# Scatter of a mixture-of-experts layer on 64 array rows, two row groups

### What is the reference?

```python
def grouped_moe(x, w_router, router_bias, w_gate, w_up, w_down):
    ...
    gates = jnp.sum(jax.nn.one_hot(idx, N_EXPERTS, dtype=jnp.float32) * w[..., None], axis=1)
    y = jnp.zeros((B * S, D), jnp.float32)
    for e in range(N_EXPERTS):
        h = jax.nn.silu(xt @ w_gate[e]) * (xt @ w_up[e])
        y = y + gates[:, e:e + 1] * (h @ w_down[e])
    return y.reshape(B, S, D).astype(x.dtype)
...
x = layer_norm(ALPHA * x + ffn, ln_g[layer, 1], ln_b[layer, 1])
```

### Which lines change?

The gate matrix is written once for each token tile, with the slots twice side by side (128 columns instead of 256 with zeros in between). It is transposed once for each token tile, two transposes instead of four, and the copy to `scatT` has 256 columns instead of 512. The scatter matmul of column half h reads rows 64h to 64h+63 of `scatT` and of `y_sb` alone. The number of scatter matmuls and their columns stay as they were.

```diff
--- before.py
+++ after.py
@@ -146,7 +146,7 @@
 
 
 
-C_IDENT, C_ALPHA, C_RANK, C_ONES, C_IOTA, C_EARLIER, C_WIDTH = 0, 128, 256, 384, 512, 832, 848
+C_IDENT, C_ALPHA, C_RANK, C_ONES, C_IOTA, C_EARLIER, C_WIDTH = 0, 128, 256, 384, 512, 640, 656
 
 M_CUM, M_REST, M_FLIP, M_WIDTH = 0, 512, 768, 896
 
@@ -170,9 +170,7 @@
     c[:, C_ONES:C_ONES + P] = 1.0
     slots = np.arange(SLOTS)
     c[:, C_IOTA:C_IOTA + SLOTS] = slots
-    c[:, C_IOTA + SLOTS:C_IOTA + 5 * SLOTS] = -NONE
     c[:, C_IOTA + SLOTS:C_IOTA + 2 * SLOTS] = slots
-    c[:, C_IOTA + 4 * SLOTS:C_IOTA + 5 * SLOTS] = slots
     c[:, C_EARLIER:C_EARLIER + 16] = (np.arange(4)[None, :] < np.arange(4)[:, None]).reshape(1, 16)
     mix[:, M_FLIP:M_FLIP + P] = s + t == P - 1
     keep = np.concatenate([same & (s <= t), same & (s > t)], 1).astype(np.int32)
@@ -225,7 +223,7 @@
         rank_tri = consts[:, C_RANK:C_RANK + P]
         ones = consts[:, C_ONES:C_ONES + P]
         iota_slots = consts[:, C_IOTA:C_IOTA + SLOTS]
-        iota_halves = consts[:, C_IOTA + SLOTS:C_IOTA + 5 * SLOTS]
+        iota_twice = consts[:, C_IOTA:C_IOTA + 2 * SLOTS]
         earlier = consts[:, C_EARLIER:C_EARLIER + 16]
         mix_consts = sb("mix_consts_sb", [P, M_WIDTH + 2 * P])
         gla_norm_w, diff_norm_w = mix_consts[:, M_WIDTH:M_WIDTH + P], mix_consts[:, M_WIDTH + P:M_WIDTH + 2 * P]
@@ -302,8 +300,8 @@
         w_lr = w_lr_parts[:, 1]
 
         xg, xgT = arena[:, 0:512], arena[:, 512:1024].rearrange("p (j n) -> p j n", j=4)
-        scatT = arena[:, 1024:1536].rearrange("p (t h n) -> p t h n", t=NT, h=2)
-        scat = arena[:, 1536:2048].rearrange("p (t h n) -> p t h n", t=NT, h=2)
+        scatT = arena[:, 1024:1280].rearrange("p (t n) -> p t n", t=NT)
+        scat = arena[:, 1536:1792].rearrange("p (t n) -> p t n", t=NT)
         pick = arena[:, 2048:2176].rearrange("p (t n) -> p t n", t=NT)
         rank_r = arena[:, 2176:2336].rearrange("p (t r e) -> p t r e", t=NT, r=ROUNDS + 1)
         gate_r = arena[:, 2336:2496].rearrange("p (t r e) -> p t r e", t=NT, r=ROUNDS + 1)
@@ -850,9 +848,7 @@
                 transpose_gathered(m + 1)
                 pe.wait_ge(scat_ready, n + 1)
                 for t in range(NT):
-                    for h in range(2):
-                        at = (2 * t + h) * P
-                        last = transpose(bank[5][:, at:at + P], scat[:, t, h, :])
+                    last = transpose(bank[5][:, P * t:P * (t + 1)], scat[:, t, :])
                 last.then_inc(scatT_psum, 1)
                 pe.wait_ge(hT_ready, n + 1)
                 stream(bank[6], hT, layer, unit0 + 8, turns0, layer_turn)
@@ -860,7 +856,8 @@
                 pe.wait_ge(scatT_ready, n + 2)
                 for t in range(NT):
                     for h in range(2):
-                        last = mm(acc[t][h][:, :], scatT[:, t, h, :], y_sb, start=False, stop=True, skip_group_check=True)
+                        rows = slice(SLOTS * h, SLOTS * (h + 1))
+                        last = mm(acc[t][h][:, :], scatT[rows, t, :], y_sb[rows, :], start=False, stop=True, skip_group_check=True)
                     last.then_inc(scattered, 1)
 
             def route_and_run(layer, first_turn):
@@ -1104,7 +1101,7 @@
                         copy_gathered(m + 1)
                         act.wait_ge(scatT_psum, n + 2)
                         act.wait_ge(scattered, NT * n + 1)
-                        copy(scatT.rearrange("p t h n -> p (t h n)"), bank[5][:, :]).then_inc(scatT_ready, 1)
+                        copy(scatT.rearrange("p t n -> p (t n)"), bank[5][:, 0:NT * P]).then_inc(scatT_ready, 1)
 
                 expert_rounds(act, more, first_turn, body)
                 return more * TURNS + TURNS
@@ -1436,7 +1433,7 @@
                         make_pick(k + 1)
                         dve.wait_ge(scatT_psum, n + 1)
                         for t in range(NT):
-                            last = v.tensor_scalar(scat[:, t, :, :].rearrange("p h n -> p (h n)"), iota_halves,
+                            last = v.tensor_scalar(scat[:, t, :], iota_twice,
                                                    rank_flat[:, t, bass.ds(k, 1)], gate_flat[:, t, bass.ds(k, 1)], ALU.is_equal, ALU.mult)
                         last.then_inc(scat_ready, 1)
                         dve.wait_ge(silu_ready, n + 2)
```

### What does the profiler show before the change?

The page is one execution under the profiler, slowest core; times in us unless marked ns, Lnnn a source line. Parts: engine busy times, 40 slices in busy tenths (PEclk is TensorE's granted clock), DMA queues, the critical chain, the costliest instruction groups (busy, mean ns, idle before and its releaser), DMA issues.

```text
span 1165.3 us, 13476 instructions
## 1 busy us (share of the span) xinstructions
PE 1092.0 (94%) x5198; PEld 482.9 (41%) x5198; DVE 264.1 (23%) x567; ACT 156.5 (13%) x262; POOL 11.4 (1%) x26
## 2 busy tenths in 40 slices
PE   5999989999999999999999789999999999999996
PEld 4998663333333333333333453333333333333332
DVE  3665842111111111111111641111111111111114
ACT  4635511000100010001001110000000100010001
POOL 1000000000000000000000000000000000000000
PEclk9999979999999999999999979999999999999998
DMA  9846685999999999999999999999999999999993
GB/s 290 272 135 252 222 337 186 385 409 408 410 410 409 409 410 410 409 410 410 410 409 403 409 353 330 405 409 409 409 409 409 410 410 409 410 410 410 410 410 156
DMA packets 123697, 430.67 MB, mean 370 GB/s; under 512 B 7997, under 2 KB 21613, under 8 KB 123666
## 3 DMA queue, kind: packets, MB, share of 16 engines
q1 hardware_dynamic: 121970, 424.42, 93.2%
q0 software_dynamic: 1696, 5.85, 1.4%
HBM read 429.18 MB, written 1.06 MB: 369 GB/s over the span
## 4 chain that ended last, share of the span: by engine, by line
PE 88%; DVE 7%; ACT 3%; issue 1%; DMA 1%; DVEq 0%; POOL 0%; SPq 0%; POOLq 0%
PE bank L830 57%; PE bank L863 10%; PE bank L812 5%; PE bank L541 4%; PE bank L560 2%; PE bank L562 2%; PE bank L561 2%; DVE xT L1451 2%; ACT arena L939 2%; PE bank L876 1%; PE bank L555 1%; DVE slot_r L1142 1%; DMA ring<-w_in_dram 1%; DVE small L1331 1%; DVE x_sb L1337 1%
## 5 line engine op out<-in xcount | busy, mean ns | idle before, releaser
L830 PE MATMUL bank<-ring,arena 128*64 128x512 f32 x2048 | 446.5, 594 | 2.1 <-DVE arena L1422 2.1
L830 PEld LDWEIGHTS bank<-ring,arena 128*64 128x64 f32 x2048 | 144.2, 137 | 299.5 <-issue 299.5
L830 PE MATMUL bank<-ring,xT 128*64 128x512 f32 x1024 | 226.8, 595 | 0.0
L863 PE MATMUL bank<-xT,arena 128*128 128x512 f32 x256 | 118.4, 605 | 28.7 <-DVE xT L1451 28.7
L1445 DVE TENSOR_TENSOR xT<-xT,bank 128x512 f32<-128x512 f32 x32 | 22.0, 688 | 524.9 <-PE bank L830 524.9
L830 PEld LDWEIGHTS bank<-ring,xT 128*64 128x64 f32 x1024 | 70.7, 137 | 133.3 <-issue 133.3
L863 PEld LDWEIGHTS bank<-xT,arena 128*128 128x128 f32 x256 | 46.0, 189 | 102.8 <-DVE xT L1451 56.9
L939 ACT ACTIVATE arena<-bank 128x512 f32<-128x512 f32 (+1 forms) x67 | 39.8, 594 | 303.0 <-PE bank L812 262.5
L1103 ACT ACTIVATE xT<-bank 128x512 f32<-128x512 f32 x32 | 19.1, 597 | 431.2 <-PE bank L830 431.1
L1451 DVE COPY xT<-bank 128x512 f32<-128x512 f32 x32 | 22.1, 692 | 220.0 <-PE bank L830 220.0
L812 PE MATMUL bank<-x_sb,arena 128*64 128x512 f32 x272 | 64.2, 593 | 0.7 <-DVE arena L1398 0.7
(11 more groups left out here) (187 smaller groups left out, 625.5 us busy)
## 6 DMA issues: line engine op xcount, KB each, us to landing
ring<-w_gate_dram SPq DMA_DIRECT2D x128, 1024.0 KB, 18.2
ring<-w_up_dram SPq DMA_DIRECT2D x128, 1024.0 KB, 18.3
ring<-w_down_dram SPq DMA_DIRECT2D x128, 1024.0 KB, 18.4
ring<-w_in_dram SPq DMA_DIRECT2D x12, 1024.0 KB, 11.0
ring<-w_out_mix_dram SPq DMA_DIRECT2D x4, 1024.0 KB, 4.9
ln_par<-ln_g_dram POOLq DMA_DIRECT2D x4, 512.0 KB, 6.7
ln_par<-ln_b_dram POOLq DMA_DIRECT2D x4, 512.0 KB, 7.6
x_sb<-x_dram SPq DMA_DIRECT2D x2, 512.0 KB, 4.1
```

The source lines that it names most:

```text
L830: last = mm(dst[SLOTS * h:SLOTS * (h + 1), :], lhs[:, k % 4, SLOTS * (k // 4):SLOTS * (k // 4 + 1)], ring[:, slot, D * kk + HALF * h:D * k ...
L863: last = mm(acc[t][h][:, :], scatT[:, t, h, :], y_sb, start=False, stop=True, skip_group_check=True)
```

### What were the times without the change?

| | before |
|---|---|
| time, median of 3 runs (lowest to highest) | 1167.13 us (1165.65 to 1168.86) |
| profiled execution, span | 1165.3 us |
| TensorE busy | 1092.0 us, 94% |
| VectorE busy | 264.1 us, 23% |
| ScalarE busy | 156.5 us, 13% |
| DMA | 430.67 MB, mean 370 GB/s |
| scatter matmuls (L863) | 118.4 us busy, 256 passes, 605 ns mean |
| scatter's gate matrix (L1439) | 0.73 us an expert |

### What happened to the run time?

Change in run time: -0.48%.

The changed kernel takes 1161.48 us (median of 20 runs, 1156.0 to 1166.99) against 1167.18 us before (20 runs, 1165.65 to 1172.68). The ratio is 0.9952 with a 95% interval of 0.9938 to 0.9965: faster by 5.7 us, or 0.5%, and less than the 15.6 us of the forecast. The profiled execution of the changed kernel has a span of 1157.9 us against 1165.3 before, 7.4 us less. A launch takes about 1.8 us more than its span (1159.79 us for this one, and of the kernel before, 1167.13 us with a span of 1165.3 us in one of its runs), so spans are compared with spans.

The account below looks back on a forecast made before the run. TensorE and the weight transfers were both taken as close limits. From 1167.1 us, 8.3 (layer 0's end and earlier buffers), 6.3 (layer 1's end) and about 1 (second expert) made 15.6 us: 1151.5 us, range 1146 to 1161.

Parts of the forecast that it names:

- what the end of each layer is worth: End of layers 0 and 1: 6.3 us each, 4.4 from an earlier last stream and 1.9 from the last scatter.
- 64-row passes in two row groups overlap in pairs: Scatter of each expert: falls from 3.70 to about 2.0 us; with two transposes fewer, 1.9 us saved an expert.
- most of this would become waits for weights: Expert rounds: TensorE's 29.0 us an expert is close to the loads' 30.7 us, so most savings turn into waits.
- the last scatter of a layer gives its 1.9 us: End of each layer: the shorter last scatter brings the end forward by 1.9 us.
- the last stream could end 4.4 us earlier against the transfers: End of layer 1: last stream ends a quarter stream after the last landing, at 1146.3 instead of 1150.7 us.
- layer 0 would end 6.3 us sooner: End of layer 0: earlier by about the same 6.3 us as the end of layer 1.
- the transfers' idle time at the start of layer 1 would take up whatever layer 0 gave: Start of layer 1: 8.5 us lost by slow transfers over 40 us are enough to absorb 8.3 us.
- buffers freed earlier in the first experts would move the transfers by 2 us more: First experts of layer 1: buffers released some 2 us earlier, so the transfers end that much earlier.
- the second expert by 1: Second expert of a layer: about 1 us more.
- the two terms of layer 1: Layer 1: buffers released earlier, some 2 us and about 1 for the second expert; and its end, 6.3 us.
- a clock lowered by the new waits: Expert rounds: half-height passes and new waits lower the granted clock, about 1195 us; chance of slower 0.02.
- the two row groups run one after the other: Scatter: no overlap, only the transposes' 6 us of TensorE time remain, about 1161 us; no chance of its own given.

Follow-up runs that it names:

- second trace of the changed kernel: Changed kernel run again without any edit: 1161.3 us against 1168.66 us for the kernel before on the same chip, ratio 0.9941; its profiled execution took 1164.09 us.

### Why was the prediction wrong: the worth of a layer's end?

The measured outcome is 5.7 us (0.5%) faster, and its main cause is that after the change the transfers of the weights set the pace of the expert rounds. The change saves 1.94 us of TensorE time for each of 32 experts, and most of it turns into waits for weights. With a quarter of each weight load left out in both kernels (but for the first four experts) the same change is worth 54.7 us (1166.3 to 1111.7 us). With full loads, and another 43 us of TensorE work taken out of the changed kernel (its scatter passes cut from 512 to 32 columns), the time moves only from 1161.3 to 1159.8 us. The forecast had this mechanism. It said 1151.5 us, range 1146 to 1161, and the time came out at 1161.5. The step that failed is what the end of each layer is worth: 6.3 us were counted at each of the two (1.9 for the shorter last scatter and 4.4 for the last stream), and 2.8 and 2.1 us were measured.

Point by point:

- That 64-row passes in two row groups overlap in pairs: right. The scatter fell from 3.70 to 1.99 us, and the forecast was 2.0. With two transposes fewer it makes 1.94 us an expert where 1.9 was forecast. The evidence, the attention's scores in half-height passes, was sound.
- That most of this would become waits for weights: right. An expert takes 27.1 us while the filled ring lasts and 30.7 us afterwards, the time of 12.58 MB at 410 GB/s; the up stream waits for 35.6 us.
- That the last scatter of a layer gives its 1.9 us: wrong, and wrong twice, as each layer has one. VectorE begins the layer norm 1.99 us after its last copy, with a scatter of 1.99 us as with one of 0.64 us. Before the change, with a scatter of 3.70 us, it was 2.08 us, so 0.1 us was to be had. The forecast took the end of the scatter for what starts the layer norm, without laying it against the last thing that VectorE itself did.
- That the last stream could end 4.4 us earlier against the transfers: mis-sized, 2.1 us. The forecast put the last landing at 1144.5 us, where the mean rate of a 5 us window ran out. But the rate tails off, and the last unit is free for use only later still. One-microsecond windows of the kernel before show the tail (the last figure is GB/s):

```profile
1144.00:1145.00 1.00, 1.00 (x8) 0.35 (x6) 0.00 (x0) 0.39 (x1) 0.00 (x0) 1.00 0.51 201
1145.00:1146.00 1.00, 1.00 (x8) 0.37 (x6) 0.00 (x0) 0.58 (x1) 0.00 (x0) 1.00 0.23 94
```

In the changed kernel the mean rate ran out at 1139.3 us, and the weight load of TensorE waited for the last down unit until 1141.5 us, 2.2 us later. The same 2.2 us on 1144.5 leave a slack of 2.2 us in the kernel before where 4.4 were counted. The last down unit is hardly the binding one, though: it held the last stream up by 0.04 us (7.13 us instead of 7.09). The last wait that counts is the one for the last up unit, at 1131.14 us, and from there TensorE's own work fills the time to the last copy.

- That layer 0 would end 6.3 us sooner: mis-sized, 2.8 us. The same scatter and the same slack stand in this term. Its last down stream and last scatter began 2.8 us earlier (632.12 and 640.11 us) than in the kernel before, and the first stream of layer 1 3.7 us earlier (687.39 us). The rows of the kernel before:

```profile
634.90 7.09 PE L830 MATMUL bank<-ring,xT 128*64 128x512 f32 x32
642.88 3.70 PE L863 MATMUL bank<-xT,arena 128*128 128x512 f32 x8 [0.90 <-DVE xT L1451]
...
691.12 13.95 PE L830 MATMUL bank<-ring,arena 128*64 128x512 f32 x64 [1.02 <-DVE arena L1422]
```

In the changed kernel the last up unit of layer 0 landed late, at 626.97 us, 3.27 us after the one before it instead of 2.56, and the gather, the transposes and the down stream follow it. Some 0.9 us of the 2.8 are an early lead of the loads, by an estimate from windows: over 200 to 210 and 210 to 220 us they ran at 317 and 381 GB/s against 304 and 358 before, which is 0.36 MB more.

- That the transfers' idle time at the start of layer 1 would take up whatever layer 0 gave: right. Layer 1 began 3.7 us earlier in the profiled pair, the transfers ended 5.2 us earlier.
- That buffers freed earlier in the first experts would move the transfers by 2 us more, and the second expert by 1: mis-sized, the difference of 5.2 and 3.7 is 1.5 us, and in a second trace of the changed kernel it was 0.9.

The ledger of the profiled pair: 2.8 us at the end of layer 0, 1.0 between the layers, 1.5 from buffers freed earlier in layer 1 and 2.1 at its end make 7.4 us, the difference of the spans. Without the 1.0 this is 6.4 us where 15.6 were forecast. Of the 1.0 us between the layers 0.1 is the earlier layer norm; the other 0.9 lies within what varies there from run to run. The matmul clock is at its half level for some of that time: in the second trace of the changed kernel the same stretch was 3.2 us longer than in the first, at a mean clock of 0.77 instead of 0.87. That trace gives 2.0 us at the end of layer 0, and 0.9 and 2.3 us for the two terms of layer 1. The medians, with all such runs in them, differ by 5.7 us in the first set of runs and by 7.4 us in the second, whose ratio of 0.9941 lies inside the interval of the first.

One rival of the forecast was a clock lowered by the new waits. It did not come: the granted clock was 1.00 from 740 to 1140 us with TensorE busy in 369 of 400 us. The other was that the two row groups run one after the other, which would have given about 1161 us. That this is nearly the measured time is chance: the scatter did fall to 1.99 us, and the time was lost to the loads.

### What carries over to other kernels?

Where a kernel lives on a buffer that it drains, and the engine's pace and the transfers' pace are 6% apart (29.0 against 30.7 us here), making the engine faster soon makes the transfers the limit: here 1.94 us saved 32 times gave 5.7 us. What is left to gain is mostly the slack at the end between the landing of the last loads and their use. Take the landing from a wait where one shows it: the mean rate of a wide window put it 2.2 us too early here, and windows of 1 us show the tail of the rate. And before a shorter last step is counted, ask what its follower did just before: if that engine is ready no sooner, the saving is nothing.

### What did the runs show of the hardware?

- Eight fp32 passes of 512 columns over 128 rows take 3.63 us to the start of the next stream, and in 64-row passes alternating between the two row groups 1.92 us: four pairs, 0.43 us apart. The Trainium skill, "TensorEngine Tiling (Array Packing)", Key Properties, says that different tiles can load weights and multiply in parallel; the trace agrees, with 1.99 us for the group where 3.70 were. The same section says that a change of tiling mode drains TensorE. Both kernels change the mode at the scatter (streams of 128x64, then 128x128 before the change and 64x128 after it), so no run here shows that cost by itself; beyond its passes the group takes 0.21 us in both.
- The 1 MiB loads from HBM hold 409 to 410 GB/s for 400 us on one core, one unit every 2.56 us. The Trainium skill, "DMA: Bandwidth & Descriptors", Where 436 GB/s comes from, works out a ceiling of 435 GB/s from the ports; the trace stays 6% below it over the long stretch.
- At the end of a row of 1 MiB loads the mean rate ran out 2.2 us before TensorE's wait for the last unit ended (1139.3 against 1141.5 us); in the second trace of the changed kernel it was 1.9 us (1143.9 against 1145.8).
- VectorE took 1.99 us from its last operation inside its nested loops to its first one behind them (2.01 us at the end of layer 0), with the short scatter, where the trace names nothing that holds it.
